# Recurrent core of a two-block model: scores and the next chunk's triangle between the steps of a level, solves in two steps, score masks shared with GpSimd

**Profiler page.** The page is one execution under the profiler, slowest core; times in us unless marked ns, Lnnn a source line. Parts: engine busy times, 40 slices in busy tenths (PEclk is TensorE's granted clock), DMA queues, the critical chain, the costliest instruction groups (busy, mean ns, idle before and its releaser), DMA issues.

```text
span 2595.0 us, 37066 instructions
## 1 busy us (share of the span) xinstructions
PE 2435.0 (94%) x15044; PEld 1421.0 (55%) x15206; DVE 1426.0 (55%) x1604; ACT 920.8 (35%) x1225; POOL 932.3 (36%) x550
## 2 busy tenths in 40 slices
PE   4989989999899999999998998999789999999997
PEld 1655548885445555555554666575345555555553
DVE  5974666553496630566314874355587640466414
ACT  3255424431154520445213323221155431355314
POOL 0212121110255531555314888001336532455331
PEclk7999999999899999999998999989999999999998
DMA  8611030000301133111312622300121122211322
GB/s 332 238 46 49 14 110 3 4 3 16 122 25 49 60 105 120 62 52 50 123 69 109 114 63 77 122 1 25 49 82 62 53 89 107 90 49 65 121 78 76
DMA packets 55370, 199.98 MB, mean 77 GB/s; under 512 B 5792, under 2 KB 15520, under 8 KB 52256
## 3 DMA queue, kind: packets, MB, share of 16 engines
q1 hardware_dynamic: 47424, 180.05, 20.3%
q10 hardware_dynamic: 7776, 17.56, 1.9%
HBM read 168.22 MB, written 29.36 MB: 76 GB/s over the span
## 4 chain that ended last, share of the span: by engine, by line
PE 79%; DVE 10%; POOL 3%; issue 3%; ACT 3%; DMA 2%; ACTq 0%; DVEq 0%; another core or an unknown queue 0%; POOLq 0%; SPq 0%
PE pt L1290 16%; PE pt L1296 15%; PE pt L1293 15%; PE pt L1875 11%; PE pt L655 7%; PE pt L425 3%; PE pt L855 2%; PE pt L2752 2%; PE pt L2758 2%; PE pt L2755 2%; DMA work<-in_w_mod 1%; PE pt L346 1%; PE pt L411 1%; DVE work L1520 1%; DVE work L3010 1%
## 5 line engine op out<-in xcount | busy, mean ns | idle before, releaser
L1240 POOL TENSOR_TENSOR slots<-work,weights_rounded 128x512 bf16<-128x512 f32 (+2 forms) x239 | 435.7, 1823 | 604.4 <-ACT weights_rounded L1412 317.5
L1293 PE MATMUL pt<-work,weights_rounded 128*128 128x512 bf16 x1208 | 327.2, 385 | 2.2
L1290 PE MATMUL pt<-rounded,weights_rounded 128*128 128x512 f32 x624 | 210.6, 454 | 12.3 <-POOL slots L1240 6.6
L1290 PE MATMUL pt<-rhs_rounded,weights_rounded 128*128 128x512 f32 x624 | 209.0, 451 | 9.0 <-DVE work L972 4.2
L655 PE MATMUL pt<-work 64*64 64x64 f32 (+3 forms) x4572 | 186.5, 244 | 19.6 <-ACT work L545 9.4
L1290 PE MATMUL pt<-hidden_rounded,weights_rounded 128*128 128x512 f32 x704 | 203.5, 424 | 0.3
L1293 PEld LDWEIGHTS pt<-work,weights_rounded 128*128 128x128 bf16 x1248 | 100.1, 99 | 168.8 <-issue 98.0
L655 PEld LDWEIGHTS pt<-work 64*64 64x64 f32 (+2 forms) x4572 | 163.0, 138 | 44.3 <-ACT work L545 13.8
L1296 PE MATMUL pt<-hidden_rounded,slots 128*128 128x512 bf16 x691 | 176.6, 387 | 1.1
L1406 ACT ACTIVATE weights_rounded<-work 128x512 fp32r<-128x512 f32 x196 | 123.9, 632 | 133.5 <-PE pt L1296 125.2
L1296 PE MATMUL pt<-rounded,slots 128*128 128x512 bf16 x607 | 167.9, 389 | 1.4 <-issue 0.2
(11 more groups left out here) (393 smaller groups left out, 4135.5 us busy)
## 6 DMA issues: line engine op xcount, KB each, us to landing
work<-in_w_up SPq DMA_DIRECT2D x64, 512.0 KB, 4.1
work<-in_w_down SPq DMA_DIRECT2D x37, 704.0 KB, 4.0
work<-in_w_mod SPq DMA_DIRECT2D x10, 2048.0 KB, 7.9
slots<-in_w_in SPq DMA_DIRECT2D x31, 512.0 KB, 3.6
slots<-in_w_up SPq DMA_DIRECT2D x24, 512.0 KB, 4.8
x_scratch<-work ACTq DMA_DIRECT2D x16, 512.0 KB, 2.6
work<-x_scratch SPq DMA_DIRECT2D x16, 512.0 KB, 7.7
slots<-in_w_v SPq DMA_DIRECT2D x10, 512.0 KB, 4.2
```

The costliest lines, as they stand in the source:

```text
L1240: did(pool, pool.tensor_tensor(dst, raw, high.bitcast(F32), ALU.subtract), name)
L1290: pe.matmul(out, whi[:, k * P:k * P + P], rhs_hi(k), start=first and k == ks[0], stop=False, skip_group_check=True)
L1293: pe.matmul(out, top_half(whi)[:, k * P:k * P + P], rhs_lo(k), start=False, stop=False, skip_group_check=True)
```

**Starting point.**

| what | value |
|---|---|
| median of 3 runs | 2596.89 us |
| the profiled execution's own time | 2596.78 us |
| its span in the profile | 2595.0 us |
| TensorE busy (PE) / weight loads (PEld) | 94% / 55% |
| VectorE / ScalarE / GpSimd busy | 55% / 35% / 36% |
| 371 to 600 us, with the recurrent core: PE / PEld busy | 209.8 / 178.8 us of 229.0 |
| the same stretch: VectorE / ScalarE / GpSimd busy | 131.7 / 88.8 / 25.9 us |
| the same stretch: granted TensorE clock | 0.99 of full speed |
| one chunk | about 26.5 us |

**Reference program.**

```python
def step(state, inp):
    r_t, w_t, k_t, v_t, kk_t, a_t = inp
    sa = jnp.einsum('bhvk,bhk->bhv', state, kk_t)
    state = (state * w_t[:, :, None, :]
             - sa[..., :, None] * (kk_t * a_t)[..., None, :]
             + v_t[..., :, None] * k_t[..., None, :])
    return state, jnp.einsum('bhvk,bhk->bhv', state, r_t)
...
_, out = lax.scan(step, state0, tuple(seq_first))
```

**Change tried.** The mask of the first 128 columns is changed, and GpSimd keeps the masks of columns 128 to 511 as float32 numbers. The score banks are now emptied by two engines: VectorE copies bank 1 (second head) under the integer masks, in one instruction per pair; ScalarE copies bank 0 (first head) whole, and GpSimd multiplies the copy with the masks in place. `products` gets a small product for each head, the crossing block in its other orientation (`below`). The order of the calls in `core_pe` changes, values go into the pairs' own banks, and `solves` multiplies the crossing block with the inverse of the lower half beside its first step, so that the middle step goes away.

```diff
-    keep = np.concatenate([(r < 64) & (k >= 0), r <= k, r < k, r <= k, m1, m1t, m1t, m1], 1).astype(np.int32)
+    keep = np.concatenate([(r < 64) == (k >= 64), r <= k, r < k, r <= k, m1, m1t, m1t, m1], 1).astype(np.int32)
...
+        tri = sb("score_masks", [P, 384])
...
+        def below(i, h):
+
+            return w(CA[i])[half(1), h * 512:h * 512 + 64]
+
+        def linked(i):
+
+            return xbuf(i)[half(0)]
...
+            did(pool, pool.tensor_copy(tri[:, :], keep[:, 128:512]), "core_zeroed")
...
+                for i in range(3):
+                    pool.wait_ge(E("scores_out"), 3 * c + i + 1)
+                    held = w(CA[i])[:, P:512]
+                    did(pool, pool.tensor_tensor(held, held, tri[:, :], ALU.mult), "scaled_or_masked")
...
+            def scores_out(c, i):
+                act.wait_ge(E("products_done"), 3 * c + i + 1)
+                did(act, act.activation(w(CA[i])[:, 0:512], score_bank(0), ACT.Copy), "scores_out")
...
                 for n in range(1, 5):
                     for i in range(3):
                         x_kept(c, n, i)
-                act.wait_ge(E("mv_done"), c + 1)
-                did(act, act.activation(W[:, CD[0]:CD[2] + 1, 0:P], bank(6)[:, 0:384].rearrange("p (i n) -> p i n", i=3),
-                                        ACT.Copy), "mv_kept")
+                    if n < 4:
+                        scores_out(c, n - 1)
                 for i in range(3):
-                    act.wait_ge(E("solve_done"), 9 * c + 0 + i + 1)
+                    act.wait_ge(E("mv_done"), 3 * c + i + 1)
+                    did(act, act.activation(w(CD[i])[:, 0:P], bank_b(i)[:, 192:320], ACT.Copy), "mv_kept")
+                for i in range(3):
+                    act.wait_ge(E("solve_done"), 6 * c + i + 1)
                     did(act, act.activation(wv(i)[half(0)], bank_a(i)[half(0), 0:256], ACT.Copy), "solve_kept")
+                    did(act, act.activation(linked(i), bank_b(i)[half(0), 0:P], ACT.Copy), "solve_kept")
                 for i in range(3):
-                    act.wait_ge(E("solve_done"), 9 * c + 3 + i + 1)
-                    did(act, act.activation(wv(i)[half(1)], bank_b(i)[half(1), 0:256], ACT.Copy), "solve_kept")
-                for i in range(3):
-                    act.wait_ge(E("solve_done"), 9 * c + 6 + i + 1)
+                    act.wait_ge(E("solve_done"), 6 * c + 3 + i + 1)
                     did(act, act.activation(zu(i), bank_a(i)[:, 0:256], ACT.Copy), "solve_kept")
...
             def scores_copy(c, i):
                 dve.wait_ge(E("products_done"), 3 * c + i + 1)
-                for h in range(2):
-                    V_(dve.copy_predicated(w(CA[i])[:, h * 512 + 64:h * 512 + 512], keep[:, 64:512],
-                                           score_bank(h)[:, 64:512]), "scores_kept")
+                V_(dve.copy_predicated(w(CA[i])[:, 512:1024], keep[:, 0:512], score_bank(1)), "scores_kept")
...
             for c in range(NC):
                 add(c, 0)
-                add(c, 1)
-                scores_copy(c, 0)
-                add(c, 2)
-                scores_copy(c, 1)
-                add(c, 3)
-                scores_copy(c, 2)
+                for n in range(1, 4):
+                    add(c, n)
+                    scores_copy(c, n - 1)
                 add(c, 4)
...
             def l_products(c):
                 if c > 0:
-                    pe.wait_ge(E("mv_kept"), c)
+                    pe.wait_ge(E("scores_out"), 3 * c)
+                    pe.wait_ge(E("scores_kept"), 3 * c)
...
                 if i == 0:
                     pe.wait_ge(E("seq_major"), 3 * c + 3)
                 else:
-                    pe.wait_ge(E("scores_kept"), 6 * c + 2 * i)
+                    pe.wait_ge(E("scores_out"), 3 * c + i)
+                    pe.wait_ge(E("scores_kept"), 3 * c + i)
                 for x, s in enumerate((B + i, KK + i)):
                     for h in range(2):
-                        ins = mm(score_bank(h)[:, x * 256:x * 256 + 256], w(s)[half(h), tt], both(Z, i, 21, tt)[half(h)])
+                        mm(score_bank(h)[:, x * 256:x * 256 + 256], w(s)[half(h), tt], both(Z, i, 21, tt)[half(h)])
+                for h in range(2):
+                    ins = mm(score_bank(h)[half(1), 0:64], w(Z + i)[half(h), tok(c, 1)], w(B + i)[half(h), tok(c, 0)])
                 ins.then_inc(E("products_done"), 1)
 
             def values(c):
-                pe.wait_ge(E("scores_kept"), 6 * c + 6)
                 for i in range(3):
+                    pe.wait_ge(E("scaled_or_masked"), 6 * c + 3 + i + 1)
+                    pe.wait_ge(E("scores_kept"), 3 * c + i + 1)
                     for h in range(2):
-                        ins = mm(bank(6)[:, i * P + h * 64:i * P + h * 64 + 64], scores(i, h, 2), seqmaj(i, 3, h))
-                ins.then_inc(E("mv_done"), 1)
+                        ins = mm(bank_b(i)[:, 192 + h * 64:256 + h * 64], scores(i, h, 2), seqmaj(i, 3, h))
+                    ins.then_inc(E("mv_done"), 1)
 
             def solves(c):
-                pe.wait_ge(E("mv_kept"), c + 1)
                 for i in range(3):
-                    pe.wait_ge(E("inverse_ready"), 18 * c + 15 + i + 1)
+                    pe.wait_ge(E("inverse_ready"), 21 * c + 18 + i + 1)
+                    pe.wait_ge(E("mv_kept"), 3 * c + i + 1)
                     for h in range(2):
                         for q in range(2):
-                            ins = mm(bank_a(i)[half(q), h * P:h * P + P], inv(c, i, h, 1, half(q)), z_and_mv(i, h, half(q)),
-                                     q == 0 or h == 0, q == 0)
+                            mm(bank_a(i)[half(q), h * P:h * P + P], inv(c, i, h, 1, half(q)), z_and_mv(i, h, half(q)),
+                               q == 0 or h == 0, q == 0)
+                        ins = mm(bank_b(i)[half(0), h * 64:h * 64 + 64], below(i, h), inv(c, i, h, 1, half(1)))
                     ins.then_inc(E("solve_done"), 1)
                 for i in range(3):
-                    pe.wait_ge(E("solve_kept"), 9 * c + 0 + i + 1)
+                    pe.wait_ge(E("solve_kept"), 9 * c + 2 * i + 2)
                     for h in range(2):
-                        ins = mm(bank_b(i)[half(1), h * P:h * P + P], crossing(i, h), wv(i)[half(0), h * P:h * P + P])
-                    ins.then_inc(E("solve_done"), 1)
-                for i in range(3):
-                    pe.wait_ge(E("solve_kept"), 9 * c + 3 + i + 1)
-                    for h in range(2):
-                        ins = mm(bank_a(i)[half(1), h * P:h * P + P], inv(c, i, h, 1, half(1)),
-                                 wv(i)[half(1), h * P:h * P + P], False, True)
+                        ins = mm(bank_a(i)[half(1), h * P:h * P + P], linked(i)[:, h * 64:h * 64 + 64],
+                                 wv(i)[half(0), h * P:h * P + P], False, True)
                     ins.then_inc(E("solve_done"), 1)
...
             for c in range(NC):
                 level_x(c, 0)
                 transposes(c, 0)
                 transposes(c, 1)
                 level_t_step(c, 0)
                 transposes(c, 2)
-                level_x(c, 1)
-                level_t_step(c, 1)
-                products(c, 0)
-                level_x(c, 2)
-                level_t_step(c, 2)
-                products(c, 1)
-                level_x(c, 3)
-                level_t_step(c, 3)
-                products(c, 2)
+                for n in range(1, 4):
+                    level_x(c, n)
+                    products(c, n - 1)
+                    level_t_step(c, n)
                 level_x(c, 4)
+                if c < NC - 1:
+                    l_products(c + 1)
                 level_t_step(c, 4)
                 values(c)
-                if c < NC - 1:
-                    l_products(c + 1)
                 solves(c)
                 ends(c)
```

More of the change, by code:

```diff
@@ L523, in units @@
                     if c > 1:
-                        pool.wait_ge(E("solve_done"), 9 * (c - 2) + 6 + i + 1)
+                        pool.wait_ge(E("solve_done"), 6 * (c - 2) + i + 1)
                     did(pool, pool.tensor_copy(inverse(c, i).rearrange("p (x n) -> p x n", x=4),
@@ L537, in core_pool @@
                     did(pool, pool.tensor_scalar(s_ended(i), s_scaled(i), small(PEND + 8 * i + c), None, ALU.mult),
-                        "state_scaled")
+                        "scaled_or_masked")
+                for i in range(3):
+                    pool.wait_ge(E("scores_out"), 3 * c + i + 1)
+                    held = w(CA[i])[:, P:512]
+                    did(pool, pool.tensor_tensor(held, held, tri[:, :], ALU.mult), "scaled_or_masked")
         def core_act(act):
@@ L609, in begin @@
                                      l_turned(i).unsqueeze(2).to_broadcast([P, 2, 5, 64]), level_masks(), ALU.mult),
-                   "levels_ready")
+                   "inverse_ready")
             def add(c, n):
@@ L627, in state_next @@
```

(7 more changed lines are left out.)

**Estimate beforehand.** The eight core chunks were taken as bound by TensorE's issue alternating with ScalarE and VectorE round trips. Per chunk, plus 1.4, plus 0.6, minus 0.95 and minus 0.3 gave 0.75 us, 6 us in all: 2602.5 us, range 2590 to 2611.

**Effect.** About level: a run takes 0.42% more time than it did.

The changed kernel is slower: 2606.38 us, median of 8 runs (2601.05 to 2615.65), against 2596.62 us for the kernel before, measured beside it in 8 runs. The ratio is 1.0042, with a 95% interval of 1.0030 to 1.0053. The profiled execution has a span of 2603.6 us, against 2595.0 us.

What follows compares the result with a forecast made beforehand.

Steps and rivals of the forecast that it cites:

- The level: In each core chunk, a level takes about 3.75 us instead of 3.06: plus 0.7 us in two levels, 1.4 us.
- The chain: Within a level, products wait for VectorE's previous score copy, behind its adds, starting some 2.85 us after the second step.
- Level 1: In level 1 of each chunk, the products come ahead of the second step: plus 0.6 us.
- Behind level 3: After level 3, products are gone and the 0.78 us wait for the values' copy is covered per pair: minus 0.95 us.
- The solves: At a chunk's solves, one step goes but ScalarE keeps nine copies, which fill that stretch: minus 0.3 us.
- GpSimd's time to spare: In the core, GpSimd's masks have time to spare; no size was given.
- The sum: Over the core, the terms add 0.75 us a chunk, 6 us in all.
- The way to the other side: Score copies come free in time, late gains stand: chunk gains 1 us, about 2588 us; chance of over 0.2% faster 0.2.

**Why the prediction was right, and where its sizes were off.**

The recurrent core works through eight chunks. In each, TensorE inverts triangular blocks in levels of two steps, and ScalarE copies the first step's result out for the second. The change puts the products that form the scores between the two steps of levels 1 to 3, moves the next chunk's triangle, the values and the masks, and shortens the solves. It was forecast at 2602.5 us, 6 us slower, with a chance of 0.51 for slower; measured was 2606.38 us against 2596.62 us, 10 us slower.

The main cause is the order. In one level of the kernel before, TensorE's second step needs only ScalarE's copy of the first step. With the products in between, it also needs the products' 1.1 us and, ahead of them, VectorE's copy of the previous pair's scores, because all pairs share two score banks and the copy stands behind the adds in VectorE's program. The level grew from 3.06 to 4.09 us. With that order alone put into the kernel before, the time was 2622.37 us against 2597.63 us (ratio 1.0096), and with the order undone in the changed kernel, and ScalarE's score copies moved out of the way as well, 2591.87 us against 2596.81 us (ratio 0.9980).

Point by point:

- **The level.** Forecast was 3.75 us in place of 3.06 us, plus 1.4 us a chunk; it was 4.09 us, plus 2.05 us. The chain was right, this term's size was the main error. The products were put at 0.8 to 0.9 us from the rate of their loads; they take 1.10 us (471.71 to 472.81), because the next load came only 0.33 us after the last of theirs; the row of the matrix products still shows wide ones running then. The same 0.33 us stood in the trace of before, where the profile puts it down to VectorE's adds, and had been read as a wait for them. The products also start later, 2.99 us after the second step's group of loads begins (forecast 2.85): this group now opens with the small products that form the crossing block, and the adds start 0.79 us into it in place of 0.69 us.
- **Level 1.** Plus 0.6 us forecast, plus 0.77 us measured; the same 0.33 us behind the products stands in it.
- **Behind level 3.** Minus 0.95 us forecast, minus 0.89 us measured. The size fits, one of its two reasons does not, so the close fit is in part luck: the products are gone from there, but that brought only 0.07 us (3.00 us in place of 3.07 us up to the loads behind level 4's first step), since VectorE's adds now stand bare and the triangle waits 0.51 us for VectorE's copy of the third pair's scores, a wait that the forecast did not have. The other 0.82 us came behind that point, where the wait of 0.78 us for the values' copy had been.
- **The solves.** Minus 0.3 us forecast, minus 0.43 us measured. One of three round trips went away, yet ScalarE keeps nine copies there, as forecast, and the gain is a third of the removed step's copies (1.20 us).
- **GpSimd's time to spare.** Right. The masking of a pair takes 1.00 us, the last pair's ends at 479.07 us, and the loads of the values follow around 481.9 us. VectorE's adds took 421 ns on average, as before. The Trainium skill, GPSIMD Engine Reference, "Specifications", says that GpSimd shares its SBUF interfaces with VectorE, and that VectorE instructions with two SBUF inputs or in a 2-port performance mode contend with it. These adds read one input from PSUM, so they are not of the first kind; the trace shows no contention, with the adds at 421 ns while the masking ran beside them (469.90 to 470.90 us).
- **The sum.** 0.75 us a chunk and 6 us in all were forecast; 1.45 us a chunk and 11.5 us over the core were measured, nearly twice as much. The core ended 12.2 us later, as it had begun 0.7 us later, and 3.6 us of these did not reach the end: in the 50.7 us behind the core TensorE was granted 0.97 of full speed in place of 0.93, and by GpSimd's first work in the next stage 1.6 us had come back. Nothing in the forecast spoke of that; it was luck, and it hid part of the sizing error.
- **The way to the other side.** It said that the copies might come free in time and that the level would keep 3.06 us, for about 2588 us in all. In the order of the change they do not: in levels 2 and 3 the products waited for VectorE's copy (0.51 us in the row of level 2's). With VectorE's copy ahead of its adds the wait for it vanished and the level was still 3.94 us, since the products still stood between the steps and the adds started 0.42 us later (2603.42 us).

One more point was learned only by a miss. With nothing but the products put back behind the second step, 2590 us were expected and 2600.96 us measured: ScalarE then held its 0.60 us copy of the scores ahead of the first-step copies of the next level, and the level stood at 3.66 us. In the changed kernel this copy ran beside the second step (469.16 to 469.76 us) and held nothing up. Every queue between the two steps has to be looked at. The Trainium skill, TensorE: Matmul & The Clock Gate, in the table at its head, calls the queues of ScalarE and VectorE strict FIFOs; the trace agrees: in that kernel the first-step copy started 1.07 us after the group of loads with the first step (470.87 to 471.94 us), right behind the other copy, and 0.58 us after that group (441.69 to 442.27 us) where the other copy had been moved away.

**What to carry to other kernels.**

Filler work fits into a wait only if it is shorter than the wait and its own inputs and buffers are free at that moment: here 1.1 us of products, which needed a bank that came free late, went into a wait of 0.36 us. Before moving work into a gap, ask which work covered the other latency so far; the products had covered VectorE's adds. When work is split over two more engines, place each new copy in that engine's program behind what the critical chain needs next; here that order alone was worth about 8 us (2600.96 us, 3.3 us above the kernel before measured beside it, against 2591.87 us, 4.9 us below it).

**What the runs showed of the hardware.**

After the float32 products with 256 moving columns, the next small load started 0.33 us after the last of the products' loads had ended, in the traces of all six kernels here and whatever the profile named as the releaser ("issue", VectorE or ScalarE). A busy sum of loads thus understates such a group: 0.76 us of loads took 1.10 us of TensorE's time.

In the stage behind the core, the granted clock fell to 1.2 GHz once in every kernel here, with TensorE busy all through. In the kernel before, it stood at 2.4 GHz during the products with 512 columns, fell at about 606.5 us, while TensorE worked at 48 products with two moving columns each (603.18 to 610.44 us), and was back at about 614 us; in the changed kernel it fell at about 620.5 us, at the end of the same products (615.36 to 620.85 us), and was back at about 624 us. How long it stayed low differed from trace to trace. The mean over 50.66 us from the end of the core was 0.97 in the changed kernel, 0.93 in the kernel before, with the products put back alone, and with ScalarE's copy moved as well, and 0.90 with VectorE's copy ahead of the adds and with the order alone in the kernel before. These means follow neither the start of the stage (586.69, 589.34 and 593.70 us: 0.93; 596.24 us: 0.90; 601.52 us: 0.97; 613.43 us: 0.90) nor anything that the change did, each comes from one trace, and the reason stays open. From 0.90 to 0.97 of 50.66 us is an estimated 3.5 us between single profiles.
